# Token transposes ahead of the norm, x on two queues, and another order of projections, in a fused decoder layer

### What is the reference?

```python
def mixer_inputs(x, norm1, w_in, q_norm, k_norm, w_gk, b_gk):
    lead = x.shape[:-1]
    u = rmsnorm(x, norm1, NORM_EPS) @ w_in
    offsets = np.cumsum(IN_SPLITS)[:-1].tolist()
    qa, ka, va, qb, kb, vb, g_low, r_b, g_a, g_b = jnp.split(u, offsets, axis=-1)
    qa = rmsnorm(qa.reshape(*lead, SWA_HEADS, SWA_HEAD_DIM), q_norm, QK_EPS)
    ka = rmsnorm(ka.reshape(*lead, SWA_KV_HEADS, SWA_HEAD_DIM), k_norm, QK_EPS)
...
def rmsnorm(x, g, eps):
    xf = x.astype(jnp.float32)
    y = xf * lax.rsqrt(jnp.mean(xf * xf, axis=-1, keepdims=True) + eps)
    return (y * g.astype(jnp.float32)).astype(x.dtype)
...
def expert_mlp(x, w1, b1, w2, b2):
    u = x @ w1 + b1
    x_glu = jnp.minimum(u[..., ::2], SWIGLU_LIMIT)
    x_lin = jnp.clip(u[..., 1::2], -SWIGLU_LIMIT, SWIGLU_LIMIT)
    return (x_glu * jax.nn.sigmoid(SWIGLU_ALPHA * x_glu) * (x_lin + 1.0)) @ w2 + b2
```

### What does the change do?

Tiles of x are transposed unscaled, as soon as they land, into all eight PSUM banks, block k of all tokens in bank k. ScalarE sums the squares of tiles 0 and 2, VectorE those of tile 1. The norm of each token is spread over all partitions by a matmul against the identity, copied to `rstd_row`, and applied together with norm1 in eight evacuations of 128x320, each of which releases one step of the first projection. Tiles 1 and 2 of x are issued on ScalarE's queue; SyncE's queue waits for tile 0 before the first weights. q is loaded as two whole units of 256 columns, and each of its projections takes 64 columns of either unit into half of the partitions. The order is k, attention values, q, then as before. b1 is loaded as 128 rows of 512 in four transfers and turned in four blocks of 128x128. Semaphores are kept by slot instead of by unit.

```diff
-W_UNITS = [C_K, C_QB, C_KB, C_VB, C_VB + UNIT] + [C_RB + UNIT * i for i in range(2)] \
+W_UNITS = [C_K, C_Q, C_Q + UNIT, C_QB, C_KB, C_VB, C_VB + UNIT] + [C_RB + UNIT * i for i in range(2)] \
     + [C_GA + UNIT * i for i in range(4)] + [C_GB + UNIT * i for i in range(4)]
-NU = 2 + len(W_UNITS)
+NU = len(W_UNITS)
...
-TILE_ORDER = [("q", j) for j in range(4)] + [("k", 0)] + [("va", t) for t in range(3)] \
+TILE_ORDER = [("k", 0)] + [("va", t) for t in range(3)] + [("q", j) for j in range(4)] \
...
+NORMED = [0, 4, 5, 6, 7]
...
-        b1r = region_g[0:EXPERTS, 5120:5120 + 2 * FF]
+        rstd_row = scratch[:, 1920:1920 + T]
...
-            for t, (_, r) in enumerate(TILES):
-                sp.dma_start(acc[0:r, t, :], x_tile(t)).then_inc(x_in[t], 16)
-                if t == 0:
-                    sp.dma_start(cst[:, 0:2 * P], consts[:, 0:2 * P]).then_inc(ident_in, 16)
-            for m in range(2):
-                for j in range(2):
-                    for g in range(KVH):
-                        h = GROUP * g + 2 * m + j
-                        sp.dma_start(unit(m)[:, :, P * j + HD * g:P * j + HD * g + HD],
-                                     w_in[0, :, h * HD:(h + 1) * HD].rearrange("(k p) c -> p k c", p=P)
-                                     ).then_inc(unit_in[m], 16)
+            sp.dma_start(acc[:, 0, :], x_tile(0)).then_inc(x_in[0], 16)
+            sp.dma_start(cst[:, 0:2 * P], consts[:, 0:2 * P]).then_inc(ident_in, 16)
+            sp.wait_ge(x_in[0], 16)
 
             def load_unit(m):
-                c = W_UNITS[m - 2]
+                c = W_UNITS[m]
                 sp.dma_start(unit(m), w_in[0, :, c:c + UNIT].rearrange("(k p) c -> p k c", p=P)
-                             ).then_inc(unit_in[m], 16)
-
-            for m in range(2, STREAM_SLOTS):
+                             ).then_inc(unit_in[m % STREAM_SLOTS], 16)
+
+            for m in range(STREAM_SLOTS):
                 load_unit(m)
-                if m == 2:
+                if m == 3:
                     sp.dma_start(cst[:, 2 * P:NCONST], consts[:, 2 * P:NCONST]).then_inc(consts_in, 16)
             for m in range(STREAM_SLOTS, NU):
...
-            pool.wait_ge(unit_in[0], 64)
-            pool.dma_start(b1r, b1[0]).then_inc(b1_in, 16)
+            pool.wait_ge(unit_in[2], 16)
+            for g in range(4):
+                pool.dma_start(sig_flat[32 * g:32 * g + 32, :], b1[0, :, 512 * g:512 * g + 512]).then_inc(b1_in, 16)
...
-            pe.transpose(ps[:, NB, 0:8], norm1_row[:, :], ident[0:8, 0:8]).then_inc(n_ready, 1)
-
+            pe.transpose(ps[:, NB, T:T + 8], norm1_row[:, :], ident[0:8, 0:8]).then_inc(n_ready, 1)
+
+
+            for t, (t0, r) in enumerate(TILES):
+                pe.wait_ge(x_in[t], 16)
+                for k in (0, 1, 2, 4, 5, 6, 7, 3):
+                    if k == 3 and t == 0:
+                        pe.wait_ge(n_freed, use(N_USES, "n1_column"))
+                    pe.transpose(ps[:, k, t0:t0 + r], acc[0:r, t, P * k:P * k + P], ident[0:r, 0:r])
             for t, (_, r) in enumerate(TILES):
-                pe.wait_ge(xn_ready, t + 1)
-                for half in range(2):
-                    u = 2 * t + half
-                    if u >= 4:
-                        pe.wait_ge(xnT_ready, u - 3)
-                    for k in range(4):
-                        mm = pe.transpose(ps[:, XB + u % 4, P * k:P * k + r],
-                                          xn[0:r, t, P * (4 * half + k):P * (4 * half + k) + P], ident[0:r, 0:r])
-                    mm.then_inc(xT_ready, 1)
-
-            pe.wait_ge(xnT_ready, 6)
...
-                pe.wait_ge(b1_in, 16)
+                pe.wait_ge(b1_in, 64)
                 take(N_USES, n_freed, "b1")
                 for gl in range(2):
-                    for f in range(KF):
-                        c = 256 * f + gl
-                        mm = pe.transpose(ps[:, NB, (gl * KF + order_of(f)) * EXPERTS:(gl * KF + order_of(f) + 1) * EXPERTS],
-                                          b1r[:, c:c + 255:2], ident[0:EXPERTS, 0:EXPERTS])
+                    for r in range(2):
+                        mm = pe.transpose(ps[:, NB, P * (2 * gl + r):P * (2 * gl + r) + P],
+                                          sig_flat[:, 256 * r + gl:256 * r + gl + 255:2], ident)
...
-                m = {"q": 0, "k": 2, "qb": 3, "kb": 4, "rb": 7, "ga": 9, "gb": 13}[kind] + j // 2
+                if kind == "q":
+                    for m in (1, 2):
+                        need_unit(m)
+                    for k in range(KD):
+                        for g in range(KVH):
+                            mm = pe.matmul(ps[HD * g:HD * g + HD, bank, 0:T], unit(1 + g)[:, k, HD * j:HD * j + HD],
+                                           xnT[:, k, :], start=(k == 0), stop=(k == KD - 1))
+                    mm.then_inc(pj_ready, 1)
+                    return
+                m = {"k": 0, "qb": 3, "kb": 4, "rb": 7, "ga": 9, "gb": 13}[kind] + j // 2
                 need_unit(m)
                 c = P * (j % 2)
                 for k in range(KD):
+                    if n == 0:
+                        pe.wait_ge(xnT_ready, k + 1)
...
-                if 1 <= n <= 5:
-                    norm_sum(n - 1)
-                if n == 6:
+                if n - 1 in NORMED:
+                    norm_sum(NORMED.index(n - 1))
+                if n == 9:
...
+            for t in (1, 2):
+                act.dma_start(acc[0:TILES[t][1], t, :], x_tile(t)).then_inc(x_in[t], 16)
+            act.wait_ge(root_warm, 1)
+            nc.scalar.activation(small[:, 62:63], small[:, 62:63], ACT.Sqrt)
+
+            for t in (0, 2):
+                r = TILES[t][1]
                 act.wait_ge(x_in[t], 16)
-                nc.scalar.activation(xn[0:r, t, :], acc[0:r, t, :], ACT.Square,
+                nc.scalar.activation(x_sq[0:r, t, :], acc[0:r, t, :], ACT.Square,
                                      accum_out=small[0:r, t:t + 1]).then_inc(ss_ready, 1)
-            for t, (_, r) in enumerate(TILES):
-                act.wait_ge(inv_ms_ready, t + 1)
-                nc.scalar.activation(small[0:r, 8 + t:9 + t], small[0:r, 4 + t:5 + t], ACT.Sqrt).then_inc(rstd_ready, 1)
+            act.wait_ge(inv_ms_ready, 1)
+            nc.scalar.activation(small[:, 8:10], small[:, 4:6], ACT.Sqrt).then_inc(rstd_ready, 1)
+            act.wait_ge(inv_ms_ready, 2)
+            nc.scalar.activation(small[0:64, 10:11], small[0:64, 6:7], ACT.Sqrt).then_inc(rstd_ready, 1)
+            for t, (t0, r) in enumerate(TILES):
+                act.wait_ge(row_psum, t + 1)
+                nc.scalar.copy(rstd_row[:, t0:t0 + r], ps[:, 7 - t, T:T + r]).then_inc(row_copied, 1)
...
-            for t, (_, r) in enumerate(TILES):
-                dve.wait_ge(ss_ready, t + 1)
-                link(dve.tensor_scalar(small[0:r, 4 + t:5 + t], small[0:r, t:t + 1], 1.0 / D, NORM_EPS, ALU.mult, ALU.add))
-                dve.reciprocal(small[0:r, 4 + t:5 + t], small[0:r, 4 + t:5 + t]).then_inc(inv_ms_ready, 1)
-            for t, (_, r) in enumerate(TILES):
-                dve.wait_ge(rstd_ready, t + 1)
-                dve.tensor_scalar(xn[0:r, t, :], acc[0:r, t, :], small[0:r, 8 + t:9 + t], None, ALU.mult
-                                  ).then_inc(xn_ready, 1)
-
+            dve.memset(small[:, 62:63], 1.0).then_inc(root_warm, 1)
             dve.wait_ge(n_ready, use(N_USES, "n1_column"))
-            dve.tensor_copy(cols[:, 0:8], ps[:, NB, 0:8]).then_inc(n_freed, 1)
+            dve.tensor_copy(cols[:, 0:8], ps[:, NB, T:T + 8]).then_inc(n_freed, 1)
+            dve.wait_ge(x_in[1], 16)
+            link(dve.tensor_tensor(x_sq[:, 1, :], acc[:, 1, :], acc[:, 1, :], ALU.mult))
+            link(dve.tensor_reduce(small[:, 1:2], x_sq[:, 1, :], AX.X, ALU.add))
+            for r, a, b, squared in ((P, 0, 2, 1), (64, 2, 3, 2)):
+                dve.wait_ge(ss_ready, squared)
+                link(dve.tensor_scalar(small[0:r, 4 + a:4 + b], small[0:r, a:b], 1.0 / D, NORM_EPS, ALU.mult, ALU.add))
+                dve.reciprocal(small[0:r, 4 + a:4 + b], small[0:r, 4 + a:4 + b]).then_inc(inv_ms_ready, 1)
             dve.wait_ge(n_freed, use(N_USES, "n1_column"))
-            for t, (t0, r) in enumerate(TILES):
-                for half in range(2):
-                    u = 2 * t + half
-                    dve.wait_ge(xT_ready, u + 1)
-                    dve.tensor_tensor(xnT[:, 4 * half:4 * half + 4, t0:t0 + r],
-                                      ps[:, XB + u % 4, :].rearrange("p (k q) -> p k q", k=4)[:, :, 0:r],
-                                      wide(cols[:, 4 * half:4 * half + 4].unsqueeze(2), [P, 4, r]), ALU.mult
-                                      ).then_inc(xnT_ready, 1)
+            dve.wait_ge(row_copied, 3)
+            for k in range(KD):
+                dve.scalar_tensor_tensor(xnT[:, k, :], ps[:, k, 0:T], cols[:, k:k + 1], rstd_row, ALU.mult, ALU.mult
+                                         ).then_inc(xnT_ready, 1)
...
```

(59 more changed lines are left out.)

### Where does the old version spend its time?

The page is one execution under the profiler, slowest core; times in us unless marked ns, Lnnn a source line. Parts: engine busy times, 40 slices in busy tenths (PEclk is TensorE's granted clock), DMA queues, the critical chain, the costliest instruction groups (busy, mean ns, idle before and its releaser), DMA issues.

```text
span 1258.3 us, 12744 instructions
## 1 busy us (share of the span) xinstructions
PE 1204.7 (96%) x5349; PEld 542.6 (43%) x5349; DVE 346.0 (27%) x727; ACT 185.8 (15%) x330; POOL 24.9 (2%) x49
## 2 busy tenths in 40 slices
PE   5999999998999999999999999999999999999987
PEld 4776678744333434343333434333333333333332
DVE  2405423614232222223132222321221313131222
ACT  2115321003111111111011111111010101010111
POOL 4101000000000000000000000000000000000000
PEclk9999998998999999999999999999999999999999
DMA  9833153943999999999999999999999999999995
GB/s 242 261 114 120 34 134 119 393 203 134 375 381 418 417 417 417 418 418 416 417 418 416 417 419 416 416 418 417 417 418 417 416 417 417 417 417 417 417 416 213
DMA packets 101484, 439.83 MB, mean 350 GB/s; under 512 B 15822, under 2 KB 31536, under 8 KB 68608
## 3 DMA queue, kind: packets, MB, share of 16 engines
q1 hardware_dynamic: 99632, 434.88, 86.8%
q0 software_dynamic: 1776, 4.09, 1.1%
q10 hardware_dynamic: 16, 0.00, 0.0%
HBM read 436.26 MB, written 3.67 MB: 350 GB/s over the span
## 4 chain that ended last, share of the span: by engine, by line
PE 74%; DMA 17%; SPq 4%; ACT 2%; DVE 1%; issue 1%; DVEq 0%; ACTq 0%
PE ps L914 25%; DMA ring<-in_w 17%; PE ps L951 13%; PE ps L581 10%; PE ps L886 7%; PE ps L968 5%; PE ps L783 3%; PE ps L810 2%; SPq L370 2%; SPq L368 2%; PE ps L928 1%; PE ps L559 1%; PE ps L895 1%; ACT xnT L1258 1%; DMA acc<-in_x_sample 1%
## 5 line engine op out<-in xcount | busy, mean ns | idle before, releaser
L914 PE MATMUL ps<-ring,hnT 128*64 128x512 f32 x2048 | 451.8, 595 | 14.7 <-DMA ring<-in_w 11.3
L914 PEld LDWEIGHTS ps<-ring,hnT 128*64 128x64 f32 x2048 | 155.4, 137 | 298.3 <-issue 262.4
L951 PE MATMUL ps<-ring,xnT 128*64 128x512 f32 x1024 | 230.6, 598 | 5.0 <-DMA ring<-in_w 3.6
L951 PEld LDWEIGHTS ps<-ring,xnT 128*64 128x64 f32 x1024 | 78.0, 138 | 150.8 <-issue 130.5
L1708 DVE TENSOR_TENSOR xnT<-ps,b1T 128x512 f32<-128x512 f32 x32 | 22.1, 692 | 415.8 <-PE ps L928 415.8
L581 PE MATMUL ps<-xnT,ring 128*128 128x320 f32 x464 | 130.3, 436 | 0.6 <-DVE xnT L1343 0.6
L1729 DVE TENSOR_TENSOR acc<-acc,ps 128x1024 f32<-128x1024 f32 x34 | 41.4, 1218 | 235.6 <-PE ps L968 235.6
L1245 ACT COPY hnT<-ps 128x1024 f32<-128x1024 f32 x32 | 32.4, 1012 | 481.1 <-PE ps L914 481.1
L581 PEld LDWEIGHTS ps<-xnT,ring 128*128 128x128 f32 x464 | 86.5, 190 | 37.8 <-issue 2.2
L886 PE MATMUL ps<-region,cst 128*128 128x512 f32 (+1 forms) x192 | 97.7, 635 | 1.6 <-DVE cst L1678 1.6
L968 PE MATMUL ps<-xnT,cst 128*128 128x512 f32 (+1 forms) x192 | 79.1, 617 | 4.2 <-ACT xnT L1258 2.7
(11 more groups left out here) (255 smaller groups left out, 668.5 us busy)
## 6 DMA issues: line engine op xcount, KB each, us to landing
ring<-in_w SPq DMA_DIRECT2D x384, 1024.0 KB, 22.1
ring<-in_w_in SPq DMA_DIRECT2D x15, 1024.0 KB, 5.7
ring<-in_w_o SPq DMA_DIRECT2D x1, 4096.0 KB, 16.3
acc<-in_x_prompt SPq DMA_DIRECT2D x4, 512.0 KB, 9.4
ring<-in_w_in SPq DMA_DIRECT2D x8, 256.0 KB, 5.8
ring<-in_w_a SPq DMA_DIRECT2D x2, 1024.0 KB, 10.2
ring<-in_w_b SPq DMA_DIRECT2D x1, 2048.0 KB, 15.4
out<-ring POOLq DMA_DIRECT2D x1, 1024.0 KB, 7.9
```

The lines of the kernel that those rows point to most:

```text
L914: mm = pe.matmul(ps[o:o + 64, q // 2, :], xeT[:, k, SLOTS * which:SLOTS * (which + 1)], ring[:, slot, 512 * q:512 * q + 512], start=(k == ...
L951: mm = pe.matmul(ps[64 * c:64 * c + 64, 6, :], hT[:, which, order_of(f), :], ring[:, slot, D * (f % 2) + 512 * c:D * (f % 2) + 512 * c + 512],
```

### What were the times without the change?

| what | value |
|---|---|
| time, median of 3 runs | 1259.48 us (1259.46 to 1260.38) |
| the profiled execution | 1260.13 us, span 1258.3 us |
| TensorE busy | 1204.7 us, 96% |
| VectorE, ScalarE, GpSimd busy | 346.0, 185.8, 24.9 us |
| granted TensorE clock, mean | 0.991 of full speed |
| DMA, first 16 us | 200 GB/s |
| DMA, first five slices of 1.75 us | 2, 223, 372, 233, 154 GB/s |
| DMA from 160 us to the end | 379 GB/s, engines busy 93% |

### Faster or slower?

Change in run time: -0.31%.

The changed kernel takes 1254.24 us (median of 20 executions, 1251.27 to 1262.1) against 1258.82 us before (20 executions, 1253.26 to 1263.27): ratio 0.9969, 95% interval 0.9954 to 0.9984, that is 3.9 us less, between 2.0 and 5.8. The two medians stand 4.6 us apart; this text goes by the ratio, since it has an interval. The forecast was 8.0 us less. One more set of executions of the same kernel gave 0.9973 (0.9957 to 0.9989).

A forecast was written before the change was run, and what follows sets the result against it. TensorE, busy for 96% of the span, was taken to set the time, so earlier work shifts all the rest. Gains of 6.9 us (start) and 1.6 (b1) less 0.5 (q) gave 8.0 us: 1251.5 us, range 1249.5 to 1254.8.

The forecast's parts named there:

- the start: Start of the projections on TensorE: forecast near 12.0 us instead of 18.93, a gain of 6.9 us.
- the rate of the first projection: First projection on TensorE: one matmul pair taken as 0.54 us, a projection tile as 4.4 us.
- The matmuls that spread the norms and the three copies: Between root and first evacuation: row matmuls and three copies, from 10.1 us to 11.3 us.
- all of x in at 7: Loading of x: 1.4 MB at 372 GB/s, begun near 2 us, in at about 7 us.
- the adverse case: Unit 0 and second-queue x tiles delay one another until 22 us: start 3 us later, 1262 us; chance of slower 0.02.
- a lead at the start shift all the rest: After the projections begin TensorE hardly stops, so earlier work shifts everything behind, expert stream included; start gain 6.9 us.
- Turning b1 in four blocks: Inside the projections: 16 small b1 transposes (2.1 us, 0.4 idle before) become four, about 0.9 us; gain 1.6 us.
- The halved q projections: q projections: halved column groups cost perhaps 3% of four tiles of 4.4 us, loss 0.5 us.
- VectorE's evacuations stay ahead of TensorE: First projection: evacuations after the first, 0.49 us each, stay ahead of one matmul pair, 0.54 us.

### Why was the prediction wrong?

The direction was right. The size was not: 3.9 us (2.0 to 5.8) were measured for a forecast of 8.0, and though 1254.24 us lies just inside the stated range of 1249.5 to 1254.8 us, the ratio applied to the 1259.48 us that the forecast started from gives 1255.6 us, outside it. Where the reordered part ends, the changed kernel is 5.2 us ahead in one profile and 3.75 us in another, where 8.0 were forecast: the start came 0.8 us (and 2.4 us) later than said, and the first projection ran at half of TensorE's rate, which cost 2.4 us (and 2.2 us). What is missing in the measured time beyond that goes with the granted clock later on, and is not explained.

**Main cause of the gain.** TensorE begins its unbroken work earlier: at 12.82 us in one profile of the changed kernel and 14.45 us in another, against 18.93 us. This has two parts. The chain from the landing of the tile of x that gates it to the first projection is 2.55 us shorter in both profiles, 6.1 instead of 8.65 us. Out of it went the scaling of x (0.76 us), the transposes (3.69 us) and the load of ScalarE's table for the square root (1.28 us), and the one evacuation that is left in it takes 0.56 us instead of 1.36; in came a longer square and sum, on VectorE (2.47 us instead of 1.15), and the spreading of the norms (1.85 us). No run takes one of these alone. The other part is that the gating tile lands earlier: before it was the last tile, at 10.28 us, and now it is tile 1, at 6.73 us once and 8.35 us once, which gives 3.55 and 1.93 us.

**Failed step: the rate of the first projection.** The forecast took 4.4 us for it, the rate of a profile in which TensorE had just transposed for 4.5 us without a break. In the changed kernel it took 6.79 and 6.59 us, and in two profiles with all of x on one queue 6.24 and 6.69 us. Its weight loads last 337 ns and one starts every 0.53 us, against 190 ns and 0.27 us further on: the lower of TensorE's two levels, 1.2 GHz, then 2.4 GHz. With TensorE kept busy by matmuls on a constant tile from 1.4 us on it took 4.55 us. The Trainium skill, page "TensorE: Matmul & The Clock Gate", section "Part 1: The HAM clock gate", says that the low rate is the default and that activity lifts it; the traces agree. In the kernel before, the transposes stood directly ahead of the projections, and the rate rose near their end, at 17.8 us. The change moved them away: they run from 5.0 to 9.8 us, and between them and the projections stand only six small matmuls and 1.06 us of waiting. In three of the four profiles of the changed kernel without extra matmuls the rate had not risen by then; in the fourth it had risen by 9.7 us and fell again at about 12.5 us. In the changed kernel as it stands this costs 2.2 to 2.4 us against the forecast, and is the largest part of the miss that the traces place.

**Mis-sized step: the start.** 12.0 us were forecast, 12.82 and 14.45 measured. The matmuls that spread the norms and the three copies were given 1.2 us; from the end of the root to the end of the copies it was 2.14 us, as the six small matmuls also ran at the lower rate (1.85 us; 0.88 us with TensorE kept busy). The other 1.6 us of the second profile are the landing of tile 1 of x, at 6.73 us once and 8.35 us once; the forecast had all of x in at 7. Its own terms, 1.4 MB at 372 GB/s from 2 us on, give 5.8 us, so 1.2 us of that figure had no source. That tile 1 came at 6.73 us in the first profile is therefore in part luck. (The sum of the adverse case is off too: a start 3 us later, with 1.1 us gained inside the projections, gives 1261.4 us and not 1262.)

**Right steps.** The forecast had a lead at the start shift all the rest, and it does: the lead of 5.17 us at the projection of the forget gate's input (69.44 against 64.27 us; the gate projection for short, with which the reordered part closes) is 5.18 us at the projection that begins at 160.81 and 155.63 us. Turning b1 in four blocks was to give 1.6 us and gave 2.0: 2.07 us of transposes with 0.37 us of waiting became 0.47 us. The halved q projections were to cost 0.5 us and cost about 0.7: the four take 17.64 us instead of 17.50, and three of the norm sums next to them 0.73 us instead of 0.54. VectorE's evacuations stay ahead of TensorE, as said. By the chain: 6.11 earlier at the start, 2.5 lost in the first projection (6.79 us against 4.31 us at the full rate), 2.0 gained at b1, 0.7 lost at q and its norms, and 0.3 gained in small differences of the other tiles leaves 5.17 us at the gate projection. The second profile leaves 3.75 us.

**Why x lands earlier is not settled.** In the kernel before, the q weights go in pieces of 64 columns behind x (the forecast spoke of 256 columns). With only these loaded as whole units, and x still on one queue ahead of the weights, x was complete at 7.91 us instead of 10.28, and the rate from 4.5 to 10 us was 315 GB/s instead of 212, where 2044 of 2216 packets had been under 512 B. The Trainium skill, page "DMA: Bandwidth & Descriptors", section "Specifications", puts the least size for line rate at 512 B, and these rates agree. But whole units do not assure an early x: the changed kernel, which has them too, had x complete at 7.9, 9.7 and, with TensorE kept busy, 8.0 us with two queues and at 8.3 and 10.1 us with one, against 10.28 and 10.01 us in two profiles with the small pieces. So the small pieces go with a lower rate, and probably with a later x; of the two queues no effect shows above the spread (the projections began at 12.82 and 14.45 us with two, at 11.79 and 15.04 us with one).

**What blurs the time.** Behind 150 us all profiles have stretches in which TensorE's granted clock is 0.50, the lower level, also while it is never idle; a mean such as 0.75 from 165 to 170 us only mixes the two levels. In the changed kernel such a stretch from about 164 to 167.5 us makes one projection take 6.13 us instead of 4.50, and the lead falls from 5.2 to 3.5 us. In the kernel before one from about 212 to 219 us gives it back, and at 221.59 against 214.73 us the lead is 6.9 us; by the spans, at the end of the two profiled executions it is 7.0 us. So the gain of the change itself is read at the gate projection; what a single execution gains hangs on these stretches too, and the time follows them.

A straight line with one slope for all kernels through the 123 executions whose clock is on record gives 0.95 us for each 0.001 of mean granted clock, and at equal clock the changed kernel is 5.5 us (within 0.7) and, in another set of executions, 4.9 us (within 0.9) faster than before, the one with TensorE kept busy 6.1 us (within 0.9). The changed kernel's mean clock was 0.9893 and 0.9890 in the two sets, that of before 0.991, which takes back nearly 2 us of the 5. All four profiles of the changed kernel without extra matmuls have such a stretch between 162 and 170 us, while the one with extra matmuls and the kernel before, with and without them, have none there; whether the change causes the lower mean clock, by shifting bursts of work against each other, or whether it is chance in these sets, stays open. The kernel with whole q units alone was 0.42% slower, 5.3 us. Against the executions of the kernel before that were run beside it (mean clock 0.9918) its mean clock of 0.9876 explains 4.0 us of that; 1.3 us (within 1.1) are left open.

### What carries over to other kernels?

When idle time ahead of TensorE's work is cut, look also at what TensorE did just before: if the change takes away a dense run of its work, allow for the first microseconds at half the rate, or give it something to do while it waits. Read the durations of weight loads, not only the granted clock, to see the level at the start. Compare two kernels by how far one is ahead at the same instruction, and not by the times of two single executions. Where a load gates the start, take its landing from more than one profile before a cause is named.

### What did the hardware show that was not expected?

- TensorE begins at half rate in every profile here, and the granted-clock column still reads 1.00 up to the first rise: where it was kept busy from 1.38 us on, its weight loads took 0.34 us up to 5.7 us, and 190 ns in the first projection. From the first rise on, the column shows a fall: it reads 0.50 from 12.85 to 15.5 us in the profile of the next point.
- The level can rise and fall again within a few microseconds: in one profile of the changed kernel with x on one queue the six small matmuls at 9.66 us took 1.08 us, close to the full rate's 0.88, and in the first projection, after 1.06 us of waiting, the weight loads took 0.34 us from 12.85 to 15.5 us.
- The level can fall in the midst of unbroken work: TensorE was never idle from 50 to 167 us in the changed kernel, and the granted clock was 0.50 from 164.2 to 167.4 us, behind a run of short matmuls.
- The same 512 KB tile landed at 6.73 and at 8.35 us in two executions of one program, and at 6.5 and 8.95 us in two of another.
